# Compression of the cached pages spread over the prompt attention, one half-group copy of VectorE in every other round

## The chip, the cores and the metric

One core of one Trainium2 chip. The time is the device time of one execution in microseconds (us), the median of several runs. Engines: PE is TensorE (PEld its weight loads), DVE is VectorE, ACT is ScalarE, POOL is GpSimd, SP is SyncE; SPq and ACTq are the queues on which SP and ACT issue DMAs.

## The reference, cut to what matters

The program is one step of a two-layer decoder for a prompt of 1024 tokens and 8 sampled sequences of 4 tokens with 8192 cached positions each. The second layer is native sparse attention (NSA) with three branches: compressed, selected, sliding window.

```python
def nsa_compress(k, pe, phi1, phi2):
    nc = L // NSA_BLOCK                       # blocks of 64 positions
    kb = k[:, :nc * NSA_BLOCK].reshape(B, nc, NSA_BLOCK, G, d) + pe[None, None, :, None, :]
    kb = kb.transpose(0, 1, 3, 2, 4).reshape(B, nc, G, NSA_BLOCK * d)
    return jax.nn.silu(kb @ phi1) @ phi2
...
old = cache_kv[li, page_table, :, 0:2].reshape(B, PAST_LEN, 2, G, d)
kcb = nsa_compress(kc_all, pe_k, phi1_k, phi2_k)
vcb = nsa_compress(vc_all, pe_v, phi1_v, phi2_v)
...
o = gate[:, :, 0] * o_cmp + gate[:, :, 1] * o_sel + gate[:, :, 2] * o_win
```

For the samples, 8 x 64 pages of 128 positions are compressed: of each page the first 1 KB of every row (k_cmp and v_cmp, two heads of 64 numbers) is read, 128 KB a page and 64 MB in all. The results, `kcT` and `vc`, are used only by the sample attention. The prompt has its own 16 blocks, and its three branches for 16 heads are computed over 8 tiles of 128 queries.

## The kernel before, in words

The second layer runs in five stages, with a barrier of all engines after each: `odd_projection`, `compress`, `nsa_prompt`, `nsa_sample`, `odd_output`. Matmuls of 32-bit numbers stand twice in the trace for each one of the program.

`compress` (L2165 to L2314) first does the bias and the prompt's own blocks (128 and 256 matmuls of the program), then the cached pages in 16 waves. A wave takes 32 pages: they land in groups of 8 (six groups of room, loads on SP's and ACT's queues in turn, L2161), DVE reorders each group with two copies, keys and values (`flatten`, L2289), and PE multiplies with `phi` in 256 matmuls (`hidden`, L2198), each of 64 rows by 64 columns, four at a time on the quarters of the array. ACT's silu (L2215) closes the wave, and after every two waves `products` (L2264, L2266) multiply by `phi2` for one sequence. Two buffers of ordered pages (`flat`) and two sets of banks let wave n+1 be prepared during wave n.

`nsa_prompt` (L2346 to L2695) goes through 256 rounds `v`. Two rounds are a pair `u` (two heads, one tile of queries, one of the branches selected or window), and 16 pairs are all of one pair of heads. They go by their count of key blocks, ascending in the first, third, ... pair of heads (1,1,2,2,3,3,4,4 and then 5,5,5,5,5,6,7,8), descending in the others. Below, a half is 16 rounds: a small half has the eight pairs of 1 to 4 blocks, a large one the others. PE does in a round:

```python
for ci in range(len(chunks(v))): turn(v, ci)              # transposes of the exponents, L2505
for u, x in issued(v): scores(u, x)                       # of pair u + 2, L2496
for ci in range(len(chunks(v - 1))): weighted(v - 1, ci)  # times the values, L2519
```

DVE adds the position bias and takes the minimum (`biased`, L2637, two pairs ahead, as the scores), and closes a pair (`finish`, L2645 to L2653). ACT takes the exponents two rounds ahead (L2576) and copies the transposes out of PSUM (L2585). The compressed branch (`cmp`) goes by quads of heads, one quad ahead. POOL makes the bias table of each pair of heads (L2481). SP loads the bias base, all queries and the table of the compressed branch at the start of the stage, then issues the copy of the old window rows to `o_nsa_win_sample` (4 MB from memory to memory) and the 17 loads of tables for the next stage (`load_tables`, L2332 to L2340). The output of the prompt stays in SBUF (`oall`) until `odd_output` multiplies it with `z` (L3440).

## Time and profile before

| | us |
|---|---|
| median of 3 runs (2993.09 to 3001.28) | 2996.16 |
| the profiled execution's own time | 2976.68 |
| its span, first to last instruction | 2974.9 |

| engine | busy us | share of the span |
|---|---|---|
| PE | 2526.7 | 85% |
| PEld | 1635.2 | 55% |
| DVE | 1267.3 | 43% |
| ACT | 874.8 | 29% |
| POOL | 141.9 | 5% |

Shares are over stages with different limits, so each stage has to be read by itself: where its engines are idle, what ended that, and what its DMA queues do. "issue" as what ended an idle time means that the engine waited for nothing that the profile shows. Instructions themselves come to PE by a DMA queue of their own (q8 in the profile, 231 packets and 3.78 MB in the whole run; PE and PEld have 28,824 records each).

### The profile page before, as it was taken

The numbers are of one execution on the slowest core, as the hardware profiler recorded it, in microseconds if no ns is written. First come the engines' busy times: TensorE is split into PE (matmuls) and PEld (weight loads), VectorE is DVE, ScalarE is ACT, GpSimd is POOL, SyncE is SP. The second block draws the span as 40 slices with busy tenths as digits, with TensorE's granted clock in tenths as the row PEclk, the third lists the DMA queues.
The fourth block names the chain that finished last, engine by engine and source line by source line (L and its number), as shares of the span: only waits on it lengthen the run. The fifth ranks groups of instructions, "written<-read, shape, count | busy, mean of one in ns | idle before, by whom it ended". The sixth has DMA issues, their size and how long they took to land. (4 is left out here: it accounts for less than half of the span.)

```text
span 2974.9 us, 76189 instructions
## 1 busy us (share of the span) xinstructions
PE 2526.7 (85%) x28824; PEld 1635.2 (55%) x28824; DVE 1267.3 (43%) x3366; ACT 874.8 (29%) x2098; POOL 141.9 (5%) x233
## 2 busy tenths in 40 slices
PE   6999888899996359989999766569999997888878
PEld 4556455566664344445555755556676664555534
DVE  2121355545553832111110444435656654666633
ACT  1111344433332210010100000036766774444400
POOL 0000000011110100000000000000000001122100
PEclk9999999999998669989999778889999998998989
DMA  4000200077764332151104677630000004776732
GB/s 181 24 15 13 70 1 1 24 228 224 233 205 105 38 116 80 54 222 48 38 31 125 205 236 246 198 144 2 2 2 2 2 2 143 218 223 216 230 115 76
DMA packets 312632, 322.60 MB, mean 108 GB/s; under 512 B 72283, under 2 KB 289547, under 8 KB 311820
## 3 DMA queue, kind: packets, MB, share of 16 engines
q1 hardware_dynamic: 225116, 233.99, 25.2%
q10 hardware_dynamic: 87152, 83.73, 9.2%
q8 instruction: 231, 3.78, 0.5%
q14 instruction: 133, 1.09, 0.1%
HBM read 290.57 MB, written 30.27 MB: 108 GB/s over the span
## 5 line engine op out<-in xcount | busy, mean ns | idle before, releaser
L2198 PE MATMUL bank<-cm_room 64*64 64x64 f32 x8192 | 168.3, 248 | 111.5 <-issue 111.4
L2021 PE MATMUL bank<-cm_room 128*128 128x512 f32 (+3 forms) x576 | 226.9, 555 | 0.0
L2198 PEld LDWEIGHTS bank<-cm_room 64*64 64x64 f32 x8192 | 157.9, 161 | 121.1 <-issue 121.0
L2585 ACT ACTIVATE np_pT<-bank 128x512 f32<-128x512 f32 (+3 forms) x384 | 164.0, 461 | 134.1 <-PE bank L2505 134.1
L2519 PEld LDWEIGHTS bank<-kv,np_pT 128*64 128x64 f32 x4224 | 143.8, 137 | 104.4 <-ACT np_pT L2585 87.7
L2289 DVE COPY cm_room<-cm_room 128x1024 f32<-128x1024 f32 x128 | 126.7, 1053 | 160.4 <-DMA cm_room<-cache_nsa_kv 107.3
L2576 ACT ACTIVATE np_p<-np_p,np_nmax 128x640 f32<-128x640 f32 (+7 forms) x256 | 187.5, 732 | 0.3 <-DVE np_nmax L2637 0.3
L313 PE MATMUL bank<-ev_hT,ev_w 128*128 128x384 f32 (+1 forms) x576 | 176.4, 466 | 6.1 <-ACT zaT L256 6.1
L2519 PE MATMUL bank<-kv,np_pT 128*64 128x64 f32 x4224 | 179.2, 228 | 0.1
L2505 PE MATMUL bank<-ident,np_p 128*128 128x128 f32 x1056 | 171.8, 286 | 2.8 <-ACT np_pcT L2596 1.0
L2021 PEld LDWEIGHTS bank<-cm_room 128*128 128x128 f32 (+1 forms) x576 | 104.6, 183 | 118.5 <-issue 107.6
L2496 PE MATMUL bank<-kT,np_q 64*128 64x512 f32 (+3 forms) x768 | 165.5, 508 | 0.0
L953 PE MATMUL bank<-ident,ms_pg 128*128 128x128 f32 x1024 | 132.6, 281 | 31.2 <-DMA ms_pg<-cache_mla 23.0
L2637 DVE CUSTOM_DVE_ANT_0 np_p<-bank,np_tab 128x128 f32<-128x128 f32 (+3 forms) x256 | 102.7, 438 | 117.8 <-PE bank L2496 109.3
L313 PEld LDWEIGHTS bank<-ev_hT,ev_w 128*128 128x128 f32 x576 | 109.7, 193 | 65.9 <-ACT zaT L256 6.5
L953 PEld LDWEIGHTS bank<-ident,ms_pg 128*128 128x128 f32 x1024 | 114.3, 143 | 47.4 <-DMA ms_pg<-cache_mla 27.9
L2505 PEld LDWEIGHTS bank<-ident,np_p 128*128 128x128 f32 x1056 | 112.5, 141 | 21.5 <-issue 2.0
L1102 ACT ACTIVATE ms_kT<-bank 128x512 f32<-128x512 f32 x128 | 75.6, 597 | 162.8 <-PE bank L953 119.1
L1150 DVE COPY ms_kT<-bank 128x512 f32<-128x512 f32 x128 | 88.4, 691 | 74.9 <-PE bank L953 74.0
L2637 DVE CUSTOM_DVE_ANT_0 np_p<-bank,np_tab,np_nmax 128x512 f32<-128x512 f32 x128 | 91.0, 748 | 63.3 <-PE bank L2496 63.3
L2040 PE MATMUL bank<-cm_room 128*128 128x384 f32 (+1 forms) x384 | 115.3, 460 | 0.0
L3379 PE MATMUL bank<-wo_odd,oo_mT 128*128 128x512 f32 x256 | 112.0, 595 | 0.0
(514 smaller groups left out, 3793.8 us busy)
## 6 DMA issues: line engine op xcount, KB each, us to landing
ms_pg<-cache_mla SPq DMA_DIRECT2D x388, 144.0 KB, 2.6
ns_pg<-cache_nsa_kv SPq DMA_DIRECT2D x320, 128.0 KB, 2.6
cm_room<-cache_nsa_kv ACTq DMA_DIRECT2D x268, 128.0 KB, 3.3
cm_room<-cache_nsa_kv SPq DMA_DIRECT2D x244, 128.0 KB, 3.4
ns_pg<-cache_nsa_kv ACTq DMA_DIRECT2D x192, 128.0 KB, 3.0
ms_pg<-cache_mla ACTq DMA_DIRECT2D x124, 144.0 KB, 3.4
ev_w<-w_in_even SPq DMA_DIRECT2D x8, 768.0 KB
cm_room<-w_in_odd SPq DMA_DIRECT2D x24, 256.0 KB, 6.9
```

The lines of the kernel that those rows point to most:

```text
L313: t = nc.tensor.matmul(bank[:, f, :widths[x3]], w[:, k, col:col + P], hT[:, x3 % 2, k, :widths[x3]], start=k == 0, stop=k == KD - 1)
L953: t = nc.tensor.transpose(bank[:, f, j * P:(j + 1) * P], pg[slot // 4][:, GP * (slot % 4) + j, k * P:(k + 1) * P], c["ident"][:])
L2021: t = nc.tensor.matmul(bank[:n, f, 0:hi - lo], hT[:, i // 3 % 2, k, at:at + n], wt[:, k, lo:hi], start=k == 0, stop=k == KD - 1)
L2040: t = nc.tensor.matmul(bank[:, f, :widths[x3]], wq[:, k, e * P:(e + 1) * P], hT[:, x3 % 2, k, :widths[x3]], start=k == 0, stop=k == KD - 1)
L2198: t = nc.tensor.matmul(out(blk)[kind * HD:(kind + 1) * HD], phi[blk * BLK:(blk + 1) * BLK, kind, x, :], rows(kind, blk, x), start=x == 0, ...
L2289: t = nc.vector.tensor_copy(flat[:, n % 2, kind, :, :, at:at + BP], land[:, m % NLAND, :, kind * KVW:(kind + 1) * KVW].rearrange("p j (g x ...
L2496: t = nc.tensor.matmul(bank[:, 2 * (g % 2) + r, 0:(hi - lo) * P], q[rows, hp, i * P:(i + 1) * P], keys[rows], start=True, stop=True)
L2505: t = nc.tensor.transpose(bank[:, f, (b - lo) * P:(b - lo + 1) * P], p[:, v % NPS, b * P:(b + 1) * P], c["ident"][:])
L2519: t = nc.tensor.matmul(o_ps(v)[half:half + HD], pT[:, slot, at:at + HD], kv[:, b0 + b, col:col + HD], start=b == 0 and x == 0, stop=b == n ...
L2576: nc.scalar.activation(p[:, v % NPS, :width(v)], p[:, v % NPS, :width(v)], ACT.Exp, bias=nmax[:, last, v % NST:v % NST + 1], scale=-1.0, a ...
L2585: nc.scalar.activation(pT[:, g % NPT, :(hi - lo) * P], bank[:, f, :(hi - lo) * P], ACT.Copy).then_inc(S["evA"], 1)
L2637: V.tensor_tensor_reduce(out=p[:, v % NPS, lo * P:hi * P], in0=bank[:, 2 * (g % 2) + r, 0:(hi - lo) * P], in1=tab[:, hp % 2, r, t0 * P:(t0 ...
```

## The change

`compress` keeps only the bias and the prompt's own blocks, as `compress_prompt`. The 16 waves go into `nsa_prompt`, one in each half. In rounds 2, 3, 5, 6, 8, 9, 11 and 12 of a half DVE does one reordering copy (keys or values of 8 pages); in round 15 PE waits until the pair before the current one is finished, does the 256 matmuls of the wave into the upper half of the banks in which outputs are summed, and waits for its silu. `products` of a sequence follow in round 3 of the next pair of heads, through the ring of banks of the transposes, and DVE copies their two results out. The loads of all pages are on SP's queue, two groups of room, which lie in parts of `kv` that are free by then; a group is asked for when the one two before it is ordered.

To make room, only 3 of the 8 pairs of heads have their queries in SBUF at a time, outputs go to memory (`o_scratch`) by pairs of heads and come back in `odd_output`, and the bias tables of POOL are gone: the queries are divided by the head's slope, and DVE's and ACT's instructions multiply by it. The copy of the window rows and the tables' loads stand behind the last outputs on SP's queue.

```diff
-        wt = place(KD * ODD_TOK).rearrange("p (k n) -> p k n", k=KD)
+        kept = PHI_EL // ODD_TOK
+        wt_kept = early["phi"][:, 0:kept * ODD_TOK].rearrange("p (k n) -> p k n", k=kept)
+        wt_rest = place((KD - kept) * ODD_TOK).rearrange("p (k n) -> p k n", k=KD - kept)
+
+        def wt(k, lo, hi):
+            return wt_kept[:, k, lo:hi] if k < kept else wt_rest[:, k - kept, lo:hi]
...
-        soon = 20
-        assert at >= PHI_EL + soon * 2 * KVW
...
-                phi_pages(nc, act, mybir.EngineType.Activation, a, c, early, 0, 16)
-                phi_pages(nc, act, mybir.EngineType.Activation, a, c, early, 16, soon)
...
...
-NLAND = 6
 CP = DB * NPAGE
-ROOM_EL = PHI_EL + NLAND * BP * PW + 2 * UP * PW + 512
...
+ROOM_EL = 29440
...
-def phi_pages(nc, eng, kind, a, c, early, lo, hi):
-
-    land = phi_room(early)[1]
-    _, pages = nc.values_load_multi_w_load_instructions(c["pages"][0:1, lo:hi], engines=[kind], min_val=0, max_val=POOL - 1)
-    for m, page in enumerate(pages, lo):
-        slot = m // BP % NLAND
-        eng.dma_start(land[:, slot, m % BP, :], a["cache_nsa_kv"][0, ds(page, 1)].rearrange("a p k g d -> (a p) (k g d)")[:, 0:PW]).then_inc(early["s_page"][slot], 16)
-
...
-def compress(nc, a, d, c, o, early):
-
-    kv, kcT, vc, kcp, vcp = (o[k] for k in ("kv", "kcT", "vc", "kcp", "vcp"))
+def compress_prompt(nc, a, d, c, o, early):
+
+    kv, kcp, vcp = (o[k] for k in ("kv", "kcp", "vcp"))
...
-        def hidden(out, rows):
-
-            for x in range(HD):
-                for kind in range(2):
-                    for blk in range(2):
-                        t = nc.tensor.matmul(out(blk)[kind * HD:(kind + 1) * HD], phi[blk * BLK:(blk + 1) * BLK, kind, x, :], rows(kind, blk, x),
-                                             start=x == 0, stop=x == HD - 1)
-            return t
...
-            @block.sync
-            def _(sp):
-                for m in range(0, NU * NB, 2):
-                    load(sp, SP, m)
-
...
-                for n in range(NU):
-                    pe.wait_ge(S["flat"], NB * (n + 1))
-                    if n >= 2:
-                        pe.wait_ge(S["hid"], n - 1)
-                    hidden(lambda blk: bank[:, 2 * (n % 2) + blk, 0:2 * UP],
-                           lambda kind, blk, x: flat[blk * BLK:(blk + 1) * BLK, n % 2, kind, x].rearrange("p g j -> p (g j)")).then_inc(S["acc"], 1)
-                    if n >= 2 and n % 2 == 0:
-                        products(n // 2 - 1)
...
-                def flatten(n):
-
-                    if n >= 2:
-                        dve.wait_ge(S["acc"], n - 1)
-                    for m in range(NB * n, NB * (n + 1)):
-                        dve.wait_ge(s_page[m % NLAND], 16 * BP * (m // NLAND + 1))
-                        at = m % NB * BP
-                        for kind in range(2):
-                            t = nc.vector.tensor_copy(flat[:, n % 2, kind, :, :, at:at + BP], land[:, m % NLAND, :, kind * KVW:(kind + 1) * KVW].rearrange("p j (g x) -> p x g j", g=NG))
-                        t.then_inc(S["flat"], 1)
...
+def nsa_prompt(nc, a, d, c, o, early):
+
+    kv, kT2, gate, kcp, vcp = (o[k] for k in ("kv", "kT2", "gate", "kcp", "vcp"))
+    kcT, vc = o["kcT"], o["vc"]
+    phi, phi2, bias = phi_view(early), early["phi2"], early["bias"]
+    NU, NB, NQ3 = CP // UP, UP // BP, 3
     bank = c["bank"]
...
-        q = sb("np_q", [P, NHP, SEQ])
+        q = sb("np_q", [P, NQ3, SEQ])
+        ob = sb("np_ob", [P, NQ3, NTILE, P])
         base = sb("np_base", [P, BT])
-        tab = sb("np_tab", [P, 2, 2, BT])
-        cbias = sb("np_cbias", [P, NH, NTILE, NC])
+        cbias = sb("np_cbias", [P, NTILE, NC])
+        flat = sb("np_flat", [P, 2, HD, NG, UP])
+        hid = sb("np_hid", [P, 2, 2, NG, NPAGE])
+        land = [kv[:, :, 0:PW].rearrange("p j (k n) -> p j k n", k=2), kv[:, :, PW:3 * PW].rearrange("p j (k n) -> p j k n", k=2)[:, :, :, 0:KVW]]
...
+        def burst(v):
+
+            return v // 16 if v % 16 == 15 else None
+
+        FLAT = (2, 3, 5, 6, 8, 9, 11, 12)
+
+        def closing(v):
+
+            return v // 32 - 1 if v % 32 == 3 and v >= 32 else None
+
...
+            b = closing(v)
+            if b is not None:
+                order.extend([(("kc", b), "D"), (("vc", b), "D")])
+        order.extend([(("kc", DB - 1), "D"), (("vc", DB - 1), "D")])
...
+                def queries(hp):
+
+                    if hp >= NQ3:
+                        sp.wait_ge(S["sc"], g0[per * (hp - NQ3 + 1)])
+                    sp.dma_start(q[:, hp % NQ3, :], d["qT"][hp * P:(hp + 1) * P, 0:SEQ]).then_inc(s_q[hp % NQ3], 16)
+
+                def outputs(hp):
+
+                    sp.wait_ge(S["o"], 2 * per * (hp + 1))
+                    sp.dma_start(d["o"][:, hp * P:(hp + 1) * P].rearrange("(i p) n -> p i n", p=P), ob[:, hp % NQ3]).then_inc(s_ob[hp % NQ3], 16)
+
+                def pages(m):
+
+                    if m >= 2:
+                        sp.wait_ge(S["flat"], 2 * (m - 1))
+                    _, at = nc.values_load_multi_w_load_instructions(c["pages"][0:1, m * BP:(m + 1) * BP], engines=[mybir.EngineType.SP], min_val=0, max_val=POOL - 1)
+                    for j, page in enumerate(at):
+                        sp.dma_start(land[m % 2][:, j], a["cache_nsa_kv"][0, ds(page, 1)].rearrange("a p k g d -> (a p) k (g d)")[:, 0:2]).then_inc(s_land[m % 2], 16)
+                queries(0)
+                queries(1)
+                sp.dma_start(cbias[:].rearrange("p i n -> p (i n)"), a["c_cbias"]).then_inc(s_tab, 16)
                 sp.dma_start(base[:], a["c_base"]).then_inc(s_base, 16)
...
+                queries(2)
+                for m in range(NU * NB):
+                    pages(m)
+                    if m % 8 == 1 and 1 <= m // 8 <= NHP - NQ3:
+                        queries(m // 8 - 1 + NQ3)
+                    if m % 8 == 2 and m >= 10:
+                        outputs(m // 8 - 1)
+                outputs(NHP - 1)
 
...
-            @block.gpsimd
-            def _(pool):
-                pool.wait_ge(s_base, 16)
-                for hp in range(NHP):
-                    if hp >= 2:
-                        pool.wait_ge(S["mx"], 2 * g0[per * (hp - 1)])
-                    for x in range(2):
-                        nc.gpsimd.tensor_scalar(tab[:, hp % 2, x, :], base[:], -SLOPES[2 * hp + x], 1.0, ALU.mult, ALU.mult).then_inc(S["bias"], 1)
...
+                def hidden(n):
+
+                    pe.wait_ge(S["flat"], 2 * NB * (n + 1))
+                    for x in range(HD):
+                        for kind in range(2):
+                            for blk in range(2):
+                                rows = slice(blk * BLK, (blk + 1) * BLK)
+                                t = nc.tensor.matmul(bank[kind * HD:(kind + 1) * HD, 6 + blk, ACC:ACC + 2 * UP], phi[rows, kind, x, :], flat[rows, kind, x].rearrange("p g j -> p (g j)"),
+                                                     start=x == 0, stop=x == HD - 1)
+                    t.then_inc(S["acc"], 1)
...
+                def products(b):
+
+                    pe.wait_ge(S["hid"], 2 * b + 2)
+                    f = ring.fill(pe, S, ("kc", b))
+                    for half in range(2):
+                        for gg in range(NG):
+                            t = nc.tensor.matmul(bank[gg * HD:(gg + 1) * HD, f, half * NPAGE:(half + 1) * NPAGE], phi2[:HD, :], hid[:HD, b % 2, half, gg, :], start=True, stop=True)
+                    t.then_inc(S["tr"], 1)
+                    f = ring.fill(pe, S, ("vc", b))
+                    for half in range(2):
+                        for gg in range(NG):
+                            t = nc.tensor.matmul(bank[:NPAGE, f, (2 * half + gg) * HD:(2 * half + gg + 1) * HD], hid[HD:, b % 2, half, gg, :], phi2[HD:, :], start=True, stop=True)
+                    t.then_inc(S["tr"], 1)
+
...
+                    if burst(v) is not None:
+                        pe.wait_ge(S["o"], v - 1)
+                        hidden(burst(v))
+                        pe.wait_ge(S["hid"], burst(v) + 1)
...
-                        nc.scalar.activation(sc[:, :, :, 0:NC], sc[:, :, :, 0:NC], ACT.Exp).then_inc(S["ce"], 1)
+                        for x in range(QUAD):
+                            t = nc.scalar.activation(sc[:, x, :, 0:NC], sc[:, x, :, 0:NC], ACT.Exp, scale=SLOPES[QUAD * quad + x])
+                        t.then_inc(S["ce"], 1)
...
+                def silu(n):
+
+                    b, half = divmod(n, 2)
+                    act.wait_ge(S["acc"], n + 1)
+                    if b >= 2:
+                        act.wait_ge(S["tr"], ring.place["vc", b - 2] + 1)
+                    nc.scalar.activation(hid[:, b % 2, :, :, half * UP:(half + 1) * UP], bank[:, 6:8, ACC:ACC + 2 * UP].rearrange("p h (g j) -> p h g j", g=NG),
+                                         ACT.Silu, bias=bias[:]).then_inc(S["hid"], 1)
...
-                        V.tensor_tensor_reduce(out=p[:, v % NPS, lo * P:hi * P], in0=bank[:, 2 * (g % 2) + r, 0:(hi - lo) * P], in1=tab[:, hp % 2, r, t0 * P:(t0 + hi - lo) * P],
-                                               scale=1.0, scalar=-NEG if x == 0 else nmax[:, 0, v % NST:v % NST + 1], op0=ALU.add, op1=ALU.min,
+                        V.tensor_tensor_reduce(out=p[:, v % NPS, lo * P:hi * P], in0=bank[:, 2 * (g % 2) + r, 0:(hi - lo) * P], in1=base[:, t0 * P:(t0 + hi - lo) * P],
+                                               scale=SLOPES[2 * hp + r], scalar=-NEG if x == 0 else nmax[:, 0, v % NST:v % NST + 1], op0=ALU.add, op1=ALU.min,
                                                accum_out=nmax[:, x, v % NST:v % NST + 1]).then_inc(S["mx"], 1)
...
+                def flatten(v):
+
+                    n, k = v // 16, FLAT.index(v % 16)
+                    if n >= 1 and k == 0:
+                        dve.wait_ge(S["acc"], n)
+                    m, kind = NB * n + k // 2, k % 2
+                    if kind == 0:
+                        dve.wait_ge(s_land[m % 2], 16 * BP * (m // 2 + 1))
+                    at = m % NB * BP
+                    V.tensor_copy(flat[:, kind, :, :, at:at + BP], land[m % 2][:, :, kind, :].rearrange("p j (g x) -> p x g j", g=NG)).then_inc(S["flat"], 1)
+
+                def compressed(b):
+
+                    f = ring.full(dve, S, ("kc", b))
+                    V.tensor_copy(kcT[:, b, :], bank[:, f, 0:P]).then_inc(S["evD"], 1)
+                    f = ring.full(dve, S, ("vc", b))
+                    V.tensor_copy(vc[:, b].rearrange("p h n -> p (h n)"), bank[:NPAGE, f, 0:2 * KVW]).then_inc(S["evD"], 1)
...
+                    if v % 16 in FLAT:
+                        flatten(v)
...
+                    if seq[j] != SAMPLE:
+                        sp.dma_start(ob[:, k], d["o"][tok0:tok0 + n, :]).then_inc(s_ob[k], 16)
...
-                        src = oall[:, seq[j], :]
+                        src = ob[:, j % NX]
+                        dve.wait_ge(s_ob[j % NX], 16 * sum(seq[i] != SAMPLE for i in range(j % NX, j + 1, NX)))```

Three places show the order. First DVE early in the loop of `nsa_prompt` (first ascending half, pair `u` = 1; np_tab or np_base is the bias, np_p the exponents' buffer, oall or np_ob the output, np_flat the ordered pages; a line of "..." leaves out the same two rows for the second head). Before:

```order
L2637 ISA np_p,np_nmax<-bank,np_tab 128x256
L2637 ISA np_nmax 128x1
...
L2645 RECIPROCAL np_coef<-np_den 128x2
L2647 TENSOR_TENSOR np_coef<-np_coef,gate 128x2
L2653 SCALAR_TENSOR_TENSOR oall<-bank,np_coef,oall 128x64 x2
L2637 ISA np_p,np_nmax<-bank,np_tab 128x384
```

and in the changed kernel:

```order
L2623 ISA np_p,np_nmax<-bank,np_base 128x256
L2623 ISA np_nmax 128x1
...
L2631 RECIPROCAL np_coef<-np_den 128x2
L2633 TENSOR_TENSOR np_coef<-np_coef,gate 128x2
L2639 SCALAR_TENSOR_TENSOR np_ob<-bank,np_coef,np_ob 128x64 x2
L2676 COPY np_flat<-kv 128x128x8 x2
L2623 ISA np_p,np_nmax<-bank,np_base 128x384
```

Rounds 2 and 3 put two copies between the end of a pair and the next bias step; the pairs `u` = 2, 3, 5 and 6 have one each, `u` = 4 has two.

Second, PE in the changed kernel at round 15 of the first half (L2444 transposes, L2435 scores, L2458 times the values; cm_phi is `phi`):

```order
L2444 MATMUL bank<-ident,np_p 128x128 x4
L2435 MATMUL bank<-kT,np_q 128x512 x2
L2497 MATMUL bank<-np_flat,cm_phi 64x64 x256
L2458 MATMUL bank<-kv,np_pT 64x64 x8
L2444 MATMUL bank<-ident,np_p 128x128 x5
```

The 256 matmuls of the wave stand in one piece between the round's scores and its weighted sum.

Third, SP at the loop's start before:

```order
L2462 DMA np_base<-c_base 128x1152
L2465 DMA np_q<-qT_scratch 128x1024 x2
L2467 DMA np_cbias<-c_cbias 128x2048
L2465 DMA np_q<-qT_scratch 128x1024 x6
L2469 DMA o_nsa_win_sample<-state_nsa_win 8x8x16256
L2332 DMA nt_qall<-qT_scratch 64x8x32 x2
L2335 DMA nt_calibi<-c_calibi 64x128 x2
```

and SP at the loop's end in the changed kernel:

```order
L2399 DMA kv<-cache_nsa_kv 128x2x128
L2391 DMA o_scratch<-np_ob 128x8x128
L2414 DMA o_nsa_win_sample<-state_nsa_win 8x8x16256
L2229 DMA nt_qall<-qT_scratch 64x8x32 x2
L2232 DMA nt_calibi<-c_calibi 64x128 x2
L2232 DMA nt_bonus<-c_bonus 64x129 x2
```

The window rows' copy and the tables moved from ahead of the loop to behind the last output, which waits for the loop's last pair.

## Rows read from the trace of the kernel before

**Rows 1.** Windows, by stage: stretch, its us, engines' busy us (number), clock, DMA

```profile
core 0: us, PE busy (x) PEld busy (x) DVE busy (x) ACT busy (x) POOL busy (x), PEclk, DMA share, GB/s
1638.90:1668.00 29.10, 28.67 (x776) 28.34 (x776) 14.08 (x16) 0.46 (x2) 0.00 (x0) 0.50 0.65 203
1668.00:1953.20 285.20, 169.90 (x8321) 160.26 (x8320) 118.76 (x149) 5.89 (x16) 0.00 (x0) 0.84 0.67 210
1953.20:1981.10 27.90, 14.59 (x168) 14.04 (x168) 6.64 (x15) 4.90 (x7) 4.60 (x4) 0.53 0.80 316
1981.10:2478.00 496.90, 493.44 (x6556) 338.58 (x6552) 301.34 (x1307) 353.07 (x918) 13.79 (x12) 1.00 0.02 6
```

**Rows 2.** Timeline of PE in compress: start, us, PE line op x number [idle before]

```profile
1903.02 2.09 PE L2198 MATMUL bank<-cm_room 64*64 64x64 f32 x128 [1.77 <-issue]
...
1912.15 2.09 PE L2198 MATMUL bank<-cm_room 64*64 64x64 f32 x128 [3.02 <-issue]
...
1935.64 2.10 PE L2198 MATMUL bank<-cm_room 64*64 64x64 f32 x128 [1.20 <-issue]
...
1946.61 2.10 PE L2198 MATMUL bank<-cm_room 64*64 64x64 f32 x128 [1.38 <-issue]
```

**Rows 3.** Windows over the last waves and over two waves earlier

```profile
1932.00:1949.00 17.00, 10.76 (x647) 10.00 (x639) 0.74 (x4) 0.60 (x2) 0.00 (x0) 1.00 0.02 5
1898.00:1918.00 20.00, 10.36 (x636) 9.82 (x638) 8.50 (x12) 0.37 (x1) 0.00 (x0) 1.00 0.68 213
```

**Rows 4.** Timeline of PE at the first wave, behind the bias's slow matmuls

```profile
1638.94 13.67 PE L2236 MATMUL bank<-cm_pe,cm_room 64*64 64x1 f32 x253 [5.13 <-PEq L1854]
...
1667.12 0.43 PE L2246 MATMUL bank<-cm_hidp,cm_phi 64*64 64x32 f32 x4 [0.39 <-ACT cm_hidp L2225]
...
1668.01 5.83 PE L2198 MATMUL bank<-cm_room 64*64 64x64 f32 x250
1675.46 2.10 PE L2198 MATMUL bank<-cm_room 64*64 64x64 f32 x128 [1.62 <-issue]
```

**Rows 5.** Groups of DVE in compress's waves: line, xcount, busy us, mean ns, idle before

```profile
L2289 DVE COPY cm_room<-cm_room 128x1024 f32<-128x1024 f32 x114 | 112.8, 1054 | 151.1 <-DMA cm_room<-cache_nsa_kv 98.1 <-PE bank L2198 53.0
```

**Rows 6.** Windows over halves of the loop: ascending small, ascending large, descending small

```profile
2110.90:2132.30 21.40, 21.40 (x242) 13.34 (x239) 15.53 (x73) 15.91 (x46) 0.00 (x0) 1.00 0.01 2
2132.30:2172.50 40.20, 40.20 (x529) 26.85 (x528) 24.51 (x98) 28.91 (x65) 2.31 (x2) 1.00 0.01 2
...
2216.20:2237.10 20.90, 20.90 (x326) 15.12 (x321) 12.08 (x66) 15.79 (x56) 2.30 (x2) 1.00 0.01 2
```

**Rows 7.** Waits in nsa_prompt: who waited for whom, us, times, longest

```profile
PEld bank L2519 <- ACT np_pT L2585: 87.7, 136, 0.8
...
PE bank L2530 <- DMA np_q<-qT_scratch: 9.5, 1, 9.5
...
DVE np_p L2637 <- POOL np_tab L2481: 4.5, 3, 1.5
```

**Rows 8.** Timeline of SP's queue at the start of nsa_prompt

```profile
1958.71 0.87 SPq L2469 DMA_DIRECT2D o_nsa_win_sample<-state_nsa_win  x1
...
1963.66 23.57 SPq L2335 DMA_DIRECT2D nt_calibi<-c_calibi  x2
1987.27 1.24 SPq L2335 DMA_DIRECT2D nt_bonus<-c_bonus  x2
...
1995.68 0.46 SPq L2340 DMA_DIRECT2D nt_one<-c_sel  x1
```

**Rows 9.** Windows over the stretch in which the window rows' copy runs

```profile
1970.00:1986.00 16.00, 11.65 (x170) 9.61 (x170) 4.70 (x23) 7.30 (x22) 0.00 (x0) 0.71 0.52 219
```

**Rows 10.** Timelines of SP's queue and ACT in compress

```profile
1858.79 4.08 SPq L2161 DMA_DIRECT2D cm_room<-cache_nsa_kv  x8
...
1948.77 0.37 ACT L2215 ACTIVATE cm_hid<-bank,cm_bias 128x128 f32<-128x128 f32 x1 [14.35 <-PE bank L2198]
```

**Rows 11.** DMA issues in the page: KB each, us to landing

```profile
cm_room<-cache_nsa_kv SPq DMA_DIRECT2D x244, 128.0 KB, 3.4
```

**Rows 12.** The chain that ended last, at the start of odd_output: start, us, what

```profile
2834.41 3.83 DMA oo_z<-z_scratch
```

194 lines of the change are left out of this document (78 added, 116 removed).

## The prediction

> **What bounds the kernel now.** I read the windows by stage first [rows 1]. The waves over the cached pages take 285.2 us, the loop of the prompt attention 496.9 us. In the loop PE is busy 493.4 us at the full clock and DMA moves 6 GB/s; DVE is busy 301.3 us, ACT 353.1 us. In the waves DMA moves 210 GB/s, and PE is busy only 169.9 us. So a memory stage could lie beside a matmul stage, if it is memory that bounds the waves.
>
> It is not memory alone, and this decides the case. The timeline of PE [rows 2] shows the waves in bursts of 128 recorded matmuls of 2.1 us, 16.4 ns each, with idle time before each that the profile puts down to nothing ("issue"). A wave has 512 such records, four bursts. While pages load, the bursts start 4.6 us apart ((1912.15 - 1903.02) / 2). The last waves have no more loads: DMA moves 5 GB/s [rows 3], the pages are ordered, and yet the bursts start 3.66 us apart ((1946.61 - 1935.64) / 3), the clock being full. 128 matmuls and their 128 weight loads are 256 instructions, and the queue that brings instructions moved 3.78 MB in 231 packets, 16 KB each, for 57,648 records of PE and PEld, 250 a packet. So a burst is one packet of instructions, and PE starves for its own instructions: the loop's matmuls are few and long and never show it. A wave costs PE not 4 x 2.1 = 8.4 us but nearly four fetches, wherever it stands.
>
> **The change, part by part.**
>
> *The page stage goes: -283 us.* The waves' stretch is 285.2 us [rows 1]; what follows the prompt's own blocks is some 2.5 us of copies and barrier, which stay.
>
> *Sixteen waves on PE inside the loop: +214 us.* PE waits for pages no more, but PE is the busy engine of the loop, so its time adds. The code ahead of a wave is slow (6556 records in 496.9 us, 9.7 us a packet), so one packet is ready beyond the current one: the wave starts in the current, goes over into the ready one, and waits for three more. That is 2.1 + 3 x 3.66 = 13.1 us, 210 us in all. In small halves the page load asked for in round 12 can still run; one fetch in each at 4.6 instead of 3.66 us is under 1 us, I take 4 us together. Bounds: 16 x 8.4 = 134 us if no fetch were seen, and 285 us if each wave cost what it costs today. I take 214 since rows 2 have just this work with idle DMA.
>
> The Trainium skill ("Runtime: NRT & Kernel Launch", Instruction fetch mechanics) says that the sequencer fetches the next 16 KiB block of 256 instructions while it executes the current one, and that fetching is hidden by the issue of instructions. The block agrees with the packets here; that it is hidden does not, by rows 2 and 3. The page also gives PE a larger store, of 2048 instructions, which would hold a wave of 1024 whole, and the sum would then take the lower bound.
>
> *Both ends of each wave: +5 us.* Ahead of it PE waits for DVE to finish the pair before, some 0.5 us; behind it for the silu (0.37 us [rows 10]; PE stood 0.39 us at the like place in the own blocks [rows 4]), another 0.5 us: 16 us. Against it, in the loop PE's weight loads wait 87.7 us for ACT's copies [rows 7], 0.34 us a round. Behind a wave ACT is done with two of them: 16 x 0.7 = 11 us back.
>
> *Products and their banks: +13 us.* Sixteen matmuls for each of 8 sequences, some 0.7 us by the 0.43 us of four records [rows 4], 6 us; and DVE's two copies sit between the bank ring's fills seven times. A fill for the next transposes then waits for DVE, about 1 us: 7 us. Bounds 3 and 25.
>
> *DVE's 128 copies: +52 us.* A copy takes 1.054 us [rows 5], 8.4 us in every half, all in rounds 2 to 12. In large halves DVE is busy 24.5 of 40.2 us [rows 6]; 8.4 us more fit, and I take 0.5 us a half for their lumps. In ascending small halves it is busy 15.5 of 21.4 us. Its 5.9 us idle spread over eight pairs, and only six of them have copies: 4.4 us, so 4 us don't fit. DVE can't catch up during the wave either, since the scores for its next bias step come behind it. In descending ones the idle is 8.8 us (20.9 - 12.1), three quarters of which is 6.6, so 1.8 us don't fit. Then the pages: the group of round 8 is asked for after round 3. Eight issues take 4.1 us [rows 10], a page lands 3.4 us after its issue [rows 11], and reading eight page numbers comes before, say 1.7 us: 9.2 us. Five rounds and two copies are 5 x 1.34 + 2.1 = 8.8 us, and the next group queues behind on the one SP queue: 2 us of waiting in each small half, and 2 more in ascending ones for lumps where two copies follow each other. I take 8 us for each of 4 ascending small halves, 4 us for each descending one, 0.5 us for the 8 large: 52 us. Bounds: if all idle time could be used, 4 x 2.5 = 10 us; if none, 128 x 1.054 = 135 us. I stay nearer the low end, since most copies stand in halves with room.
>
> *The tail on SP: +31 us.* Before, the window rows' copy was issued at 1958.7 and hidden under the loop; the queue took nothing more until 1987.3, and the last table went out at 1996.1 [rows 8]. It moved about 219 GB/s [rows 9], 19 us for its 4.06 MB. Now both stand behind the last outputs, and those wait for the loop's last pair; SP then waits for the copy, and all engines for SP. From the end of the loop: outputs 0.5, issue 0.9, copy 19 with 2 of latency, then the tables' 8.9 us (1987.27 to 1996.14): 31 us. Bounds: the copy alone, 19 us, and 37 us, the stretch as it was. Nothing hides it: the next stage starts behind the barrier.
>
> *Start of the loop's stage: -7 us.* Queries come first and the compressed branch's table is a sixteenth, so the first matmul waits some 3 us less of 9.5; the 4.5 us of waits for POOL's tables go [rows 7]. The exponent in four pieces instead of one costs 0.5 us once ahead of the loop and hides later.
>
> *Output stage: +3 us.* The first tiles wait for another 512 KB each beside z, which took 3.83 us with its latency [rows 12]; 1.3 us for each of two tiles, then loads run ahead.
>
> At nothing: the split scaling of the queries in `odd_projection` (DVE waits for PE there), 16 silus on ACT (28.9 of 40.2 us busy even in a large half), stores of the outputs and loads of queries during the loop (DMA is idle). If ACT's or DMA's cover went, it would be 16 x 0.37 = 6 us, and a few us of slower fetches.
>
> Sum: -283 + 214 + 5 + 13 + 52 + 31 - 7 + 3 = +28 us. On the profiled execution's own 2976.7 us that makes 3005; the median of the runs shown, 2996.2, lies 19.5 us above it, and the same sum on it gives **3024 us**, slower by 0.9%. The stage that vanishes was itself bound by PE's fetches, so most of it comes along, and what would be gained goes to VectorE in the small halves and to the tail.
>
> **The rivals.**
>
> 1. *Instructions are there in time* (chance 0.12). Between the waves PE has over 20 us of slow code in which packets could be fetched ahead; from four packets held in store, a wave sees no fetch. Then it is 8.4 us, 134 instead of 214, and the time is 2944. The page of the Trainium skill named above would have it so. For it: nothing in the loop measures a fast burst behind slow code with DMA idle. Against it: the bias's matmuls took 13.7 us for 253 records, slow code too, and the first wave still stopped after 250 records [rows 4].
>
> 2. *VectorE's copies vanish in its idle time* (0.15): 10 instead of 52 us gives 2982. For it: DVE is busy only 301 of 497 us, and it runs two pairs ahead. Against it: the small halves' 5.9 us. It decides if the loads of pages keep up.
>
> 3. *Waves cost what they cost today* (0.12). Page loads fall into them and the clock drops: it was 0.84 in the stage [rows 1], though 1.00 in the last two waves [rows 3]. With 285 instead of 214 us the time is 3095. With copies that hide nothing it is 3107 (0.05).
>
> 4. *It evens out* (0.16): tail 19, copies 30, ends and products 10 give 2996 - 283 + 214 + 10 + 30 + 19 - 4 = 2982 to, with half of that saved, 3000.
>
> My forecast has 0.40, spread from 3000 to 3050.
>
> **How the numbers follow.** About 0.3%, 9 us, is what a measurement of this kernel tells from no change. Faster by more than that (below 2987): rival 1, most of rival 2, a little of 4: 0.25. Within: the rest of 2 and 4 and the lower edge of the forecast, 0.17. Slower: 0.58. The range must leave out at most 2 in 10: I take 2950 to 3080, which cuts off rival 1's full gain and the worst of rival 3. The forecast's own range is 3000 to 3050.
>
> **What the changed profile would show.** The page stage gone, its own-block part still about 29 us. In the loop, 16 pieces of 512 records of the new line, each 12 to 14 us from first to last, with idle time put down to "issue" between bursts of 128; 8.4 us would be rival 1, 17 rival 3. Large halves 13 to 15 us longer than 40.2, ascending small ones some 22 us longer than 21.4, with DVE waiting for `kv`'s pages and PE's scores waiting for DVE. Between the loop's last pair and the next stage's first instruction, some 33 us with nothing but SP's queue and the window rows' copy; without that gap the tail's term is wrong. If the large halves grow by more than 16 us, copies hurt there too, and the sum is too low.

## The result and the profile after

| | before | changed |
|---|---|---|
| median of 4 runs each | 2994.62 | 3062.79 |
| lowest and highest | 2981.03 to 3001.28 | 3054.5 to 3073.48 |
| the profiled execution's own time | 2976.68 | 3067.44 |
| its span | 2974.9 | 3065.6 |

The changed kernel takes 1.0236 times as long, 95% interval 1.0203 to 1.0268: 68 us slower where 28 were forecast. The profiled execution of before lies 18 us under its median and that of the change 5 us above, so between the two profiles stand 91 us; they say where the time is, and overstate it by some 20.

Windows of the changed kernel, by stage (start of the loop's stage, loop, tail, sample stage, output stage; columns as in [rows 1]):

```profile
1671.40:1696.60 25.20, 15.06 (x168) 14.53 (x168) 6.65 (x15) 5.17 (x10) 0.00 (x0) 0.52 0.53 173
1696.60:2536.10 839.50, 690.62 (x14875) 508.96 (x14872) 420.82 (x1449) 402.07 (x974) 0.00 (x0) 0.90 0.30 88
2536.10:2568.40 32.30, 0.27 (x7) 0.13 (x3) 0.74 (x4) 0.00 (x0) 0.00 (x0) 0.54 0.46 164
2568.40:2921.90 353.50, 280.41 (x3432) 171.12 (x3432) 215.22 (x545) 142.88 (x361) 65.55 (x65) 0.89 0.70 217
2921.90:3065.60 143.70, 125.33 (x394) 60.21 (x394) 50.86 (x74) 11.94 (x28) 0.00 (x0) 0.93 0.36 128
```

The page stage is gone: the loop begins at 1696.6 instead of 1981.1. The loop takes 839.5 us instead of 496.9 [rows 1], 342.6 more. PE's busy time in it grew by 197 us, and the rest, 145 us, is idle time that the loop did not have. The granted clock fell from 1.00 to 0.90, so part of the 197 us is no new work. The same 1056 transposes show it, first before, then changed (line, count, busy us, mean ns, idle before):

```profile
L2505 PE MATMUL bank<-ident,np_p 128*128 128x128 f32 x1056 | 171.8, 286 | 2.8 <-ACT np_pcT L2596 1.0
...
L2444 PE MATMUL bank<-ident,np_p 128*128 128x128 f32 x1056 | 184.3, 301 | 18.9 <-DVE kcT L2681 15.4
```

In a stretch of the changed loop at clock 1.00 (1746.8 to 1797.8) one takes 284 ns, as before; in one at 0.50 (1910.7 to 1934.4) it takes 447 ns.

The same by halves, one ascending small, ascending large, descending large and descending small half. [Rows 6] answer to the first, second and fourth: 21.40, 40.20 and 20.90 us. The line ahead of the four is the third, the large descending half, in the kernel before.

```profile
2172.50:2216.20 43.70, 43.04 (x599) 31.42 (x598) 24.43 (x99) 28.50 (x68) 0.00 (x0) 1.00 0.01 2
...
1941.00:1987.60 46.60, 40.09 (x912) 28.50 (x908) 27.53 (x98) 25.18 (x57) 0.00 (x0) 1.00 0.32 93
1987.60:2043.50 55.90, 48.38 (x1002) 38.38 (x999) 23.35 (x76) 25.01 (x52) 0.00 (x0) 0.88 0.26 78
2043.50:2108.90 65.40, 51.57 (x1156) 38.47 (x1151) 35.47 (x126) 35.24 (x96) 0.00 (x0) 0.97 0.29 85
2108.90:2153.00 44.10, 35.19 (x714) 24.05 (x715) 20.00 (x69) 16.34 (x45) 0.00 (x0) 0.77 0.41 119
```

The large ascending half grew by 15.7 us, as much as a wave with its ends. The small ones grew by 25.2 and 23.2 us, so about 10 and 8 us went beside the wave. The large descending half grew by 21.7 us, though the forecast took 16 us as the most for a large half and more as a sign that its sum is too low. Its round 3 has products, and it grows by as much where pages and copies are cut (e14: 20.6 us), so the copies are not what it shows.

One wave on PE's timeline (as [rows 2]):

```profile
2210.79 2.66 PE L2497 MATMUL bank<-np_flat,cm_phi 64*64 64x64 f32 x164
2214.50 2.09 PE L2497 MATMUL bank<-np_flat,cm_phi 64*64 64x64 f32 x128 [1.05 <-issue]
2218.80 2.10 PE L2497 MATMUL bank<-np_flat,cm_phi 64*64 64x64 f32 x128 [2.20 <-issue]
2222.27 1.61 PE L2497 MATMUL bank<-np_flat,cm_phi 64*64 64x64 f32 x92 [1.38 <-issue]
```

It is 13.1 us from first to last and has the stops for code (idle time that ends with "issue") that the forecast wanted. This one is among the shortest; the groups of the whole loop give the mean (line, count, busy us, mean ns, idle before):

```profile
L2497 PE MATMUL bank<-np_flat,cm_phi 64*64 64x64 f32 x8192 | 152.6, 236 | 99.9 <-issue 71.2 <-DVE np_ob L2639 28.5
...
L2676 DVE COPY np_flat<-kv 128x1024 f32<-128x1024 f32 x128 | 133.3, 1052 | 40.7 <-DMA kv<-cache_nsa_kv 40.6
...
L2590 ACT ACT_TABLE_LOAD x16 | 20.5, 1283 | 0.3
...
L2549 ACT ACT_TABLE_LOAD x15 | 19.2, 1283 | 0.3
```

Sixteen waves are 152.6 + 71.2 = 223.8 us, 14.0 each: the stops are 71 us where the forecast had 214 - 134 = 80, and the busy part is 153 us where 16 x 8.4 = 134 were forecast. Ahead of them PE waited 28.5 us for VectorE's `finish`. VectorE itself waited 40.6 us for pages. And a line that the forecast had not thought of: each silu loads a table on ScalarE, 1.283 us, and the next exponential loads its own again.

The waits of the loop, in part (who waited for whom, us, times, longest):

```profile
DVE np_flat L2676 <- DMA kv<-cache_nsa_kv: 40.6, 14, 4.9
...
ACT np_p L2549 <- DVE np_nmax L2623: 33.1, 14, 5.4
...
PE bank L2497 <- DVE np_ob L2639: 28.5, 8, 6.7
...
PE bank L2444 <- DVE kcT L2681: 15.4, 7, 2.7
```

Behind the loop, SP's queue (timeline):

```profile
2536.76 0.88 SPq L2414 DMA_DIRECT2D o_nsa_win_sample<-state_nsa_win  x1
...
2539.20 18.23 SPq L2232 DMA_DIRECT2D nt_calibi<-c_calibi  x2
...
2564.86 0.45 SPq L2237 DMA_DIRECT2D nt_one<-c_sel  x1
2568.44 0.40 SPq L2831 DMA_DIRECT2D ns_win<-state_nsa_win  x1
```

That is the tail as forecast: 32 us from the last output to the next stage, 30 more than before.

### The profile page after: what moved, and what is told of

It reads as the page before. It is cut to its first block and busy times, and to the rows that moved or that the text cites. A ratio compares the mean times of both kernels' runs of the same rounds, so it can differ in the third digit from the quotient of the medians.

```text
span 3065.6 us, 76238 instructions
## 1 busy us (share of the span) xinstructions
PE 2546.2 (83%) x28824; PEld 1640.4 (54%) x28824; DVE 1255.1 (41%) x3358; ACT 919.1 (30%) x2142; POOL 123.7 (4%) x217
## 5 line engine op out<-in xcount | busy, mean ns | idle before, releaser
L2497 PE MATMUL bank<-np_flat,cm_phi 64*64 64x64 f32 x8192 | 152.6, 236 | 99.9 <-issue 71.2
L2623 DVE CUSTOM_DVE_ANT_0 np_p<-bank,np_base 128x128 f32<-128x128 f32 (+3 forms) x256 | 102.4, 438 | 311.4 <-PE bank L2435 311.1
L2458 PEld LDWEIGHTS bank<-kv,np_pT 128*64 128x64 f32 x4224 | 152.8, 144 | 127.6 <-ACT np_pT L2558 82.4
L2458 PE MATMUL bank<-kv,np_pT 128*64 128x64 f32 x4224 | 189.8, 235 | 19.2 <-DVE np_ob L2639 9.7
L2497 PEld LDWEIGHTS bank<-np_flat,cm_phi 64*64 64x64 f32 x8192 | 143.7, 150 | 116.0 <-issue 80.8
L2444 PE MATMUL bank<-ident,np_p 128*128 128x128 f32 x1056 | 184.3, 301 | 18.9 <-DVE kcT L2681 15.4
L2549 ACT ACTIVATE np_p<-np_p,np_nmax 128x640 f32<-128x640 f32 (+7 forms) x256 | 187.5, 732 | 33.5 <-DVE np_nmax L2623 33.1
L2435 PE MATMUL bank<-kT,np_q 64*128 64x512 f32 (+3 forms) x768 | 178.5, 544 | 10.6 <-DVE np_nmax L2623 10.6
L2676 DVE COPY np_flat<-kv 128x1024 f32<-128x1024 f32 x128 | 133.3, 1052 | 40.7 <-DMA kv<-cache_nsa_kv 40.6
L313 PEld LDWEIGHTS bank<-ev_hT,ev_w 128*128 128x128 f32 x576 | 108.3, 190 | 64.3 <-ACT zaT L256 6.5
L2444 PEld LDWEIGHTS bank<-ident,np_p 128*128 128x128 f32 x1056 | 120.4, 148 | 39.9 <-issue 18.1
L2025 PE MATMUL bank<-cm_phi,cm_room 128*128 128x512 f32 (+3 forms) x288 | 118.2, 553 | 0.0
L2025 PE MATMUL bank<-cm_room 128*128 128x512 f32 (+3 forms) x288 | 117.0, 549 | 0.0
L2881 ACT ACTIVATE ns_kT<-bank 128x512 f32<-128x512 f32 x128 | 75.1, 588 | 127.4 <-PE bank L2962 64.1
## 6 DMA issues: line engine op xcount, KB each, us to landing
kv<-cache_nsa_kv SPq DMA_DIRECT2D x512, 128.0 KB, 2.3
ns_pg<-cache_nsa_kv SPq DMA_DIRECT2D x320, 128.0 KB, 2.8
ns_pg<-cache_nsa_kv ACTq DMA_DIRECT2D x192, 128.0 KB, 3.4
ev_w<-w_in_even SPq DMA_DIRECT2D x8, 768.0 KB, 10.8
```

What stands on the lines that cost most here:

```text
L313: t = nc.tensor.matmul(bank[:, f, :widths[x3]], w[:, k, col:col + P], hT[:, x3 % 2, k, :widths[x3]], start=k == 0, stop=k == KD - 1)
L2025: t = nc.tensor.matmul(bank[:n, f, 0:hi - lo], hT[:, i // 3 % 2, k, at:at + n], wt(k, lo, hi), start=k == 0, stop=k == KD - 1)
L2435: t = nc.tensor.matmul(bank[:, 2 * (g % 2) + r, 0:(hi - lo) * P], q[rows, hp % NQ3, i * P:(i + 1) * P], keys[rows], start=True, stop=True)
L2444: t = nc.tensor.transpose(bank[:, f, (b - lo) * P:(b - lo + 1) * P], p[:, v % NPS, b * P:(b + 1) * P], c["ident"][:])
L2458: t = nc.tensor.matmul(o_ps(v)[half:half + HD], pT[:, slot, at:at + HD], kv[:, b0 + b, col:col + HD], start=b == 0 and x == 0, stop=b == n ...
L2497: t = nc.tensor.matmul(bank[kind * HD:(kind + 1) * HD, 6 + blk, ACC:ACC + 2 * UP], phi[rows, kind, x, :], flat[rows, kind, x].rearrange("p ...
```

## The experiments

"Loop" is the window from the first scores to the last `finish`, 839.5 us in the changed kernel. The kernel before ran from 2974 to 3004 us over all its runs. So the kernels that ran once (e2 to e7, e9, e10, e13, e14 and e16) are read by their loops, and differences of under about 10 us there are not relied on; that 10 us is a guess, since no loop was profiled twice. The kernels of e2 to e6 and of e14 leave out or change part of the work, as the texts ahead of them say, and their sampled rows are not the reference's.

**First: tail, copies, waves, tables.** The tail's DMAs go behind the second batch of pages.

```diff
                     pages(m)
+                    if m == 1:
+                        sp.dma_start(a["o_nsa_win_sample"]..., a["state_nsa_win"]...).then_inc(s_win, 16)
+                        load_tables(sp, a, d, o["tables"])
```

> The window-row copy and the 17 table loads are issued on SP right behind the pages of batch 1 instead of behind the last output. My theory (the tail's term, 31 us in the forecast, and the trace of the changed kernel shows 32 us between the loop's last VectorE instruction at 2536.3 and the first of the sample stage at 2568.4): that gap closes to about 3 us and the time falls by 28 to 32 us, to about 3033. Some 2 to 4 us of page landing late in the first half are allowed for. Rival: the 4.2 MB or so of rows and tables push the pages of the first three halves back, VectorE waits for them there, and half or more of the gain is lost: a fall of 15 us or less, with VectorE's wait for kv in the first halves grown from some 3 us each to over 5.

Measured: 3050.69 us, 1.0216 of before (1.0183 to 1.025). Loop and first half:

```profile
1698.90:2549.00 850.10, 695.25 (x14867) 513.92 (x14868) 420.80 (x1449) 402.22 (x974) 0.00 (x0) 0.89 0.30 90
1698.90:1760.10 61.20, 37.00 (x774) 26.04 (x774) 24.27 (x92) 20.77 (x58) 0.00 (x0) 0.80 0.38 122
```

The tail shrank to 6.5 us as expected, but the loop grew by 10.6, all in the first half, where VectorE waited 15.0 us at once for pages behind the window rows' 4 MB. The ratio hardly moved: of 26 us the profile shows 15 left, the ratio's step from 1.0236 to 1.0216 some 6, which is within the two intervals. The term of the forecast is right; put at this place, the transfer holds up the pages. The rival was nearer.

Copies cut to a 64th (`flat[:, kind, 0:1, ...]`, with one memset of `flat` ahead of the loop):

> VectorE's 128 copies keep their places, waits and counts, but each copies one of 64 elements of a head (16 columns instead of 1024), the rest of the flat tile being zeroed once ahead of the loop; the compressed keys are therefore not the reference's. Waves, pages, silus and products are as in the changed kernel (loop 839 us in its profile). Theory 1, the copies are what the forecast mis-sized (52 us in the sum, but the halves grew by some 112 us beyond waves and their ends): the loop shortens by 90 to 115 us, to 725 to 750, PE's waits for VectorE ahead of the waves of descending small halves (6 us each) vanish. Theory 2, the copies cost the 52 us and the other 60 are the fallen TensorE clock and ScalarE's table loads: the loop shortens by 45 to 60 us, to 780 to 795, and the clock in the small halves stays at 0.80 to 0.88.

Waves cut to one step (`for x in range(1)` in `hidden`):

> The waves are cut to one of 64 steps (4 program matmuls in place of 256); copies, pages, silus with their table loads, products and all waits stay; the hidden layer is therefore not the reference's. Theory 1 (costs add): the loop shortens by the 224 us that the waves take in the profile and by nothing else, from 839 to about 615, still some 118 us over the loop before. Theory 2 (the clock that the waves' instruction-bound stretches lose is a cost of its own): with the clock back at 1.00 the loop shortens by 240 to 280 us, to 560 to 600. Theory 3 (VectorE catches up in the waves, so copies hide under them): without waves less than 200 us comes back, and the loop stays above 640.

Silu replaced (`ACT.Silu` by `ACT.Exp`):

> The 16 silus of the waves use the exponential in their place, which the trace shows in the same table as the loop's other ScalarE work (31 table loads of 1.28 us in the loop of the changed kernel, 40 us of ScalarE); the hidden layer is not the reference's. Theory 1: the second load of each wave lies ahead of an exponential that PE waits for, and the first partly ahead of the silu: the loop shortens by 16 to 35 us. Theory 2: ScalarE has slack of more than 1.3 us at every wave's end and the loads come early: less than 6 us.

Measured, the loops of the three in this order (each from its own profile):

```profile
1705.90:2500.20 794.30, 680.09 (x14870) 501.44 (x14869) 312.69 (x1449) 401.21 (x974) 0.00 (x0) 0.92 0.32 93
```

```profile
1700.80:2353.40 652.60, 564.21 (x6804) 384.06 (x6804) 421.12 (x1449) 403.66 (x974) 0.00 (x0) 0.87 0.38 111
```

```profile
1695.30:2524.70 829.40, 682.24 (x14871) 503.34 (x14870) 420.71 (x1448) 362.22 (x943) 0.00 (x0) 0.91 0.30 89
```

The copies cost 45 us, not 90 or more: theory 2 of e2. Taking the waves out gave back 187 us of the 224 that they take, which is theory 3's number but not its reason. PE's waits for VectorE are nearly the same with waves and without (65 and 62 us), so nothing shows VectorE to catch up in a wave. PE's waits for silus grew from 7.5 to 23.7 us, since no wave hides the table load ahead of them any more, and the clock fell further, to 0.87. The loop of e4 is 10 us shorter, between the two theories and at the edge of what one run can tell; PE's idle time in it fell by 1.7 us only. ScalarE's busy time fell by the whole 40 us, but most of that was slack.

e3 also showed something small. Where PE stops, the clock follows; two stretches of 3.5 us in its third half:

```profile
1794.50:1798.00 3.50, 0.79 (x19) 0.68 (x14) 3.30 (x8) 0.00 (x0) 0.00 (x0) 1.00 0.00 0
1798.00:1801.50 3.50, 3.50 (x41) 2.99 (x40) 1.23 (x8) 1.68 (x4) 0.00 (x0) 0.59 0.39 122
```

In the first PE waits, 2.7 us of it for VectorE to empty a bank of `products`, in the second it works at 0.59 of the clock.

**Second: pages, clock, another engine for the copies.** In e5 `pages(m)` returns at once for m >= 2. In e6 each wave takes 16 steps of 256 columns. In e7 the copies move:

```diff
-                    if v % 16 in FLAT:
-                        flatten(v)
...
+            @block.gpsimd
+            def _(pool):
+                for m in range(NU * NB):
+                    if m % NB == 0 and m:
+                        pool.wait_ge(S["acc"], m // NB)
+                    pool.wait_ge(s_land[m % 2], 16 * BP * (m // 2 + 1))
+                    for kind in range(2):
+                        nc.gpsimd.tensor_copy(flat[:, kind, :, :, at:at + BP], land[m % 2]...).then_inc(S["flat"], 1)
```

> Only the pages of the first two batches are loaded (16 of 512); the 128 copies, waves and everything else stay, and copy those two batches again and again, so the compressed keys are not the reference's. In the changed kernel VectorE waits 40.6 us in 14 stretches for pages to land; with copies cut to 1/64 it still waited 35.8 us in 11, and the waves of descending small halves still began 4 to 7 us after PE was ready. Theory 1 (the landings are what is late there): those waits and the 28.5 us that PE waits ahead of four waves vanish, and the loop shortens by 30 to 45 us, from 839 to about 800. Theory 2 (VectorE's wait comes out of its slack, PE waits there for the order of VectorE's work): under 15 us. If in addition the fetch of PE's code competes with the pages' transfers, the waves shorten from 14.0 to under 13.2 us each.

```profile
1701.40:2477.10 775.70, 675.01 (x14872) 496.61 (x14872) 420.33 (x1449) 402.09 (x974) 0.00 (x0) 0.94 0.04 11
```

```profile
L2497 PE MATMUL bank<-np_flat,cm_phi 64*64 64x64 f32 x8192 | 141.4, 226 | 69.6 <-issue 58.0 <-DVE np_ob L2639 11.2
```

64 us less, more than theory 1 asked. Waves fell to 141.4 + 58.0 = 199.4 us, 12.5 each: 24 us of the 64 are shorter waves, 11 in busy time, by the higher clock, and 13 in stops for code. That pages delay PE's code is not shown by this: with the copies cut, the stops are 62.9 us with pages (e2) and 65.9 without (e14). PE's wait for `finish` fell by 17 us. This is the largest single cost that the cuts found beside the waves.

> Each wave keeps its place and about its time on PE, but takes 64 program matmuls of 256 columns instead of 256 of 64 columns, so PE isn't short of code and stays dense; the hidden layer is not the reference's. A 64x256 record takes 0.19 us and a 64x512 one 0.30 in the trace, so such a wave should take 12.5 to 14.5 us. Theory 1 (the clock's fall comes from the code-starved waves, and it costs in the rounds behind them): the clock stays at 0.97 or above in all halves, and besides the waves the loop shortens by 15 to 40 us. Theory 2 (the clock falls because PE waits for its neighbours at the ends of the waves and in small halves, not through code): the small halves stay below 0.90, and the rest of the loop moves by less than 8 us.

```profile
1693.30:2425.60 732.30, 652.79 (x8726) 438.72 (x8727) 421.07 (x1449) 401.75 (x974) 0.00 (x0) 0.92 0.34 100
```

```profile
1771.58 7.14 PE L2497 MATMUL bank<-np_flat,cm_phi 64*64 64x256 f32 x128
```

The wave took 7.14 us at full clock, not 12.5 to 14.5: I had estimated it from the scores' rows, whose tiles are 64x128; here four 64x64 quadrants of the array take turns, 56 ns a record. The waves fell by 97.6 us (126.2 in all), the loop by 107.2, so 10 us beside them. Small halves stayed at 0.80 to 0.92 of the clock. So theory 2 holds better: the clock falls because PE waits at its neighbours, and the stops for code cost little beside the waves themselves. e14 below says the same from the other side: its waves stop for 65.9 us, nearly as before, and its clock is 0.96.

> The 128 copies go from VectorE to GpSimd, which is idle in the loop; same tiles, same counts, pages wait only there. Theory 1 (VectorE's queue is what the copies cost, 45 us by the run with copies cut to 1/64, and the landing waits that stand ahead of VectorE's other work are 30 us more): the loop falls from 839 to 760 to 790 us. Rival (the wait moves along: GpSimd's copy of 1024 elements takes 2 us or more, VectorE's own work slows by sharing SBUF with it, and the copies end later than today in small halves): the loop falls by less than 25 us or grows, with PE's wait for np_flat ahead of waves.

```profile
1709.00:2481.00 772.00, 667.41 (x14874) 493.38 (x14872) 341.32 (x1320) 401.01 (x974) 239.80 (x124) 0.95 0.32 94
```

```profile
L2430 POOL COPY np_flat<-kv 128x1024 f32<-128x1024 f32 x124 | 241.2, 1983 | 519.1 <-PE bank L2507 374.5 <-DMA kv<-cache_nsa_kv 144.6
```

GpSimd needs 1983 ns for what VectorE does in 1052, and yet the loop is 67 us shorter. Eight copies a half are 16 us, and it now stands still for pages alone: it waited 145 us for them, and PE waited 4.3 us for it. Theory 1.

> As the run with copies on GpSimd, and in addition the window-row copy and the table loads are issued on SP behind the pages of batch 6 (a half of large pairs) instead of behind the last output. Run e1 gained 27 us at the tail and lost 11 in its first half, where the 4 MB copy held up pages by 15 us. Here the half is a large one and only GpSimd waits for pages: 24 to 27 us less than the run with copies on GpSimd alone, thus 2.95 to 2.99 ms in all if that run gives 45 to 75 us, level with the kernel before (2980) or up to 30 us under it. Rival: the transfer holds the second half's wave as it did the first's, and 10 us or more of it is lost again.

Measured: 3000.58 us, 1.0043 of before (1.0027 to 1.006); the tail is gone, but the half with the 4 MB copy took 71.1 us instead of 53.5 in e7, so the rival is right on that part: PE waited 13.4 us at once for GpSimd's copies ahead of the wave of this half.

**Third: products, and the wave in pieces.** In e9 the two copies of `compressed(b)` go to ScalarE (`"D"` to `"A"` in the ring's order, `ACT.Copy` for `V.tensor_copy`). In e10 the wave is two pieces, here on top of e7:

```diff
+                    if v % 16 == 13:
+                        pe.wait_ge(S["o"], v - 1)
+                        hidden(v // 16, 0)
                     if burst(v) is not None:
                         pe.wait_ge(S["o"], v - 1)
-                        hidden(burst(v))
+                        hidden(burst(v), 1)
```

> The only edit to the changed kernel: the two copies that take a sequence's compressed keys and values out of the bank ring go from VectorE to ScalarE (16 copies in all). The trace of the changed kernel shows PE's transposes waiting for VectorE's copy of kcT 15.4 us in 7 stretches of up to 2.7 us. In run e3, without waves, the windows of a descending large half show PE busy 0.79 of 3.5 us there and the clock at 0.59 in the next 3.5 us. Theory 1 (each of the 7 stalls costs its length and as much again in refilling and at half clock): the loop shortens by 18 to 35 us, from 839 to about 812, nearly all in halves 2, 4, 6 and so on, in which products stand in round 3. Theory 2 (the stall is short and slack takes it, as my forecast of 7 us for all seven had it): under 10 us.

```profile
1692.40:2515.90 823.50, 691.64 (x14872) 508.13 (x14871) 417.47 (x1435) 406.60 (x988) 0.00 (x0) 0.90 0.31 89
```

16 us less, between the theories. The first three large halves with products shrank by 4 to 8 us and the last by 2, the small ones with products by at most 1.4, and PE's wait for `kcT` of 15.4 us became 0.9. The clock stayed at 0.90 and PE's busy time at 691 us, so the gain is the length of the stalls and no more.

> Against run e7 (copies on GpSimd, loop 772 us, waves 13.1 us each): the wave is cut in two, the 128 program matmuls of the keys in round 13 and the 128 of the values in round 15, each into its own half of the partitions. Theory 1 (PE starves only once it has used up the code that was fetched ahead, about 256 matmul records or two packets, and the gaps of 4 to 5 us in a wave are that): each piece has at most one gap, a wave takes 9 to 10.5 us in all, and the loop shortens by 35 to 60 us, to about 725. Rival 1 (two kinds share the array side by side, and one kind alone runs at half the pace): pieces of 6.5 to 7 us, no change within 10 us. Rival 2 (the two rounds between the pieces are too short to fetch two packets at 3.66 us each in small halves): gain of 1.5 to 2.5 us a wave, 25 to 40 us.

```profile
1726.75 7.68 PE L2506 MATMUL bank<-np_flat,cm_phi 64*64 64x64 f32 x256
```

No stop inside a piece but one of 0.7 us in 32, and yet 7.68 us a piece, 30 ns a record instead of 16.4. That is rival 1's mechanism, but costlier than it said: the loop grew from 772.0 to 809.0 us.

> All together: copies on GpSimd (e7: loop 67 us shorter), split wave (as the run before), products' copies on ScalarE, and the tail's transfers in SP's slack inside the loop: the 4 MB window copy in eight pieces of 508 KB behind the second page batch of the half that follows a large one, where SP waits for the wave anyway, the table loads behind the second of them. By sums: run e8 stands at 1.0043 of the kernel before with 11 us lost to its window copy; without that loss 1.0006; the split gives 25 to 60 us, the products 15 to 30. Theory: 2905 to 2950 us, 1.5 to 3% under the kernel before. Rival: PE is so close to its own busy time in the loop (about 620 us with the waves) that the parts don't add, and less than 25 us of them comes: 2965 to 2985.

Measured: 3015.38 us, 1.0106 (1.006 to 1.0152), above both ranges. The pieces by kind cost what the other remedies gave.

> As run e11 in all but the way the wave is cut: round 13 takes the first block of every page (both kinds, 128 program matmuls, rows 0 to 63 of the array), round 15 the second. Run e10 showed that the code gaps vanish in pieces of 256 records, but that a piece of one kind takes 7.68 us, 30 ns a record, where the undivided wave ran its bursts at 16.4 ns. Theory (the two kinds, which write to different columns of the array, run side by side; rows don't matter): a piece takes 4.2 to 4.4 us without a gap, a wave 8.6 instead of 15.8 to 16.1, and the time falls by 90 to 115 us against e11, to about 2910, some 2.5 to 3% under the kernel before. Rival (only matmuls that differ in rows and in columns run side by side): pieces of 7.7 us again, and the time stays at 3005 to 3025.

Measured: 3072.75 us, 1.0273 (1.0244 to 1.0303), loop 883.3 us. The rival's pieces of 7.7 us, but not its time; what it missed is in the descending small halves:

```profile
1881.04 13.92 PE L2510 MATMUL bank<-np_flat,cm_phi 64*64 64x64 f32 x256 [4.16 <-POOL np_flat L2434]
...
1881.00:1895.00 14.00, 13.96 (x258) 13.87 (x260) 0.00 (x0) 0.00 (x0) 0.00 (x0) 0.50 0.54 160
```

This piece begins at half clock and stays there to its end, 13.92 us at 0.50, though PE is busy 13.96 of 14.00 us. Most pieces that begin at full clock take 7.68.

**Fourth, what was still open.** In e13, on the changed kernel, each piece takes two quadrants on a diagonal (`blk = kind ^ turn`). In e14 the cuts of e2 and e5 stand together. e15 is e11 with e13's pieces.

> The only edit to the changed kernel: the wave is cut in two pieces of 128 program matmuls, in rounds 13 and 15. The first takes keys of block 0 and values of block 1 in turn, the second values of block 0 and keys of block 1, so that neighbours still differ in rows and in columns of the array, as runs e10 and e12 showed they must to run side by side. Theory 1 (what the wave costs above 8.5 us is the fetch of its code, which rounds 13 and 14 now hide in large part): pieces of 4.2 to 4.6 us without a gap, 8.4 to 9.2 a wave instead of 14.0, and the loop shortens by 60 to 85 us, from 839 to about 765. Theory 2 (fetching 16 KiB packets is a rate over the whole half, so that gaps come back in the second piece or in the rounds behind it): the loop shortens by less than 35 us.

> Both cuts of runs e2 (copies of 1/64: loop 794) and e5 (only 16 of 512 pages loaded: loop 776) in one, against the changed kernel's 839; the compressed keys are not the reference's. Theory 1 (copies and page loads each cost on their own: 45 and 64 us): 839 - 109 = 730 us. Theory 2 (the copies cost nearly all through the wait for pages that stands ahead of them in VectorE's queue): near 770, hardly less than without pages alone. By the forecast's own terms, waves, ends and products alone would give 497 + 214 + 5 + 13 = 729.

> As run e11 (3015 us, 1.0106 of the kernel before), but the wave cut along the diagonal as in e13 instead of by kind, whose pieces took 15.8 to 16.1 us a wave. Theory: 8.6 us a wave, 16 x 7.3 = 117 us less, of which some is lost where GpSimd's copies are not done by round 13 of a small half: 2900 to 2940 us, 0.970 to 0.983 of the kernel before. Rival: the shorter waves leave less time for pages and copies in small halves, PE waits for np_flat there 5 us or more a half, and the time stays above 2960.

Measured for e13: pieces of 7.68 us again, loop 888.7, outside both theories; the explanation by rows and columns of e12's text falls. 66.5 us of this loop are PE's waits for VectorE's copies, since the first piece now stands in round 13, right behind the last of them. e15: 3032.61 us, 1.0123 (1.0085 to 1.0161), its rival, with 30.9 us of waits for GpSimd's copies. All that three cuts share is that a piece uses two of the four quadrants. Whether the quadrant or the accumulator in it must rest between two records was not tried. e14:

```profile
1693.70:2447.40 753.70, 660.73 (x14868) 488.72 (x14868) 312.84 (x1449) 400.90 (x974) 0.00 (x0) 0.96 0.04 11
```

It closes the account as a square of four loops: without both 753.7, pages alone 794.3, copies alone 775.7, both 839.5. Pages cost 41, copies 22, and each makes the other dearer by 23. Neither theory alone: the sum is 86 us. PE's idle time (loop less busy time) fell from 148.9 to 93.0 us, and its busy time by 30 us, though the matmuls are the same: the clock was 0.96 instead of 0.90.

Cut by steps, all four quadrants stay in turn (e16, on the changed kernel; e17, with all remedies):

```diff
-                    for x in range(HD):
+                    if part == 1:
+                        for kind in range(2):
+                            for blk in range(2):
+                                rows = slice(kind * HD, (kind + 1) * HD)
+                                t = nc.tensor.matmul(bank[rows, 6 + blk, ACC:ACC + 2 * UP], c["ident"][rows, rows], part0[rows, blk, :], start=True, stop=False)
+                    for x in range(part * HD // 2, (part + 1) * HD // 2):
```

> The only edit to the changed kernel: the wave is cut in two by its 64 steps, 32 in round 13 and 32 in round 15, each with all four quadrants of the array in turn. ScalarE copies the first piece's sums out (PE waits for it, 0.5 us as for the silu), and the second piece starts by adding them with four matmuls by the identity. Theory 1 (four quadrants in turn run side by side at 16.4 ns a record; the gaps were code fetch): pieces of 4.2 to 4.5 us without a gap, about 8.9 and 0.5 us in place of 14.0, and the loop falls from 839 to 760 to 785; small halves lose part of it, because the first piece now waits for the copies of round 12. Theory 2 (16.4 ns is reached only in long bursts): pieces of 6 us or more, loop not under 830.

```profile
1852.98 3.84 PE L2505 MATMUL bank<-np_flat,cm_phi 64*64 64x64 f32 x246
1857.90 0.39 PE L2505 MATMUL bank<-np_flat,cm_phi 64*64 64x64 f32 x10 [1.08 <-issue]
```

246 records in 3.84 us are 15.6 ns each: four quadrants give the pace back, and one stop is left. The stops of the loop fell from 71.2 to 32.7 us. But the loop is 830.7, only 9 us shorter, which one run does not tell from no change: the first piece now comes so soon behind the last copies that PE waits for them:

```profile
PE bank L2505 <- DVE np_flat L2691: 64.3, 16, 10.8
```

So 38 us of stops for code went, and 36 us more of waiting at the pieces (64.3 for copies instead of 28.5 for `finish`) came in their place.

> As e15 (3033 us, 1.0123 of the kernel before, waves of 16.6 us), with the wave cut by steps as in e16: copies on GpSimd, products' copies on ScalarE, tail's transfers in SP's slack. Theory: waves of 8.9 us and 0.5 us more of waiting, so 16 x 7.2 = 115 us less than e15: 2900 to 2935 us, 0.970 to 0.982 of the kernel before. Rival: in small halves the time goes into waiting for GpSimd's copies (22 us in e15), and the run ends between 2940 and 2985, level with the kernel before or under it by less than 1.5%.

Measured: 2980.15 us in 10 runs, 0.998 of before (0.9961 to 0.9999), loop 762.4. The rival: PE waits 19.9 us for GpSimd's copies and 34.1 for code.

> As e17 (2980 us, 0.998 of the kernel before, loop 762 us), but with the wave whole in round 15. Theory 1 (the split takes 2 us of code gaps from a wave in large halves and gives 1 us back in its second wait, in small halves nothing or less): the loop comes out within 10 us of e17's, 755 to 770, by e7's 772 less the 16 of e9 and some 0 to 11 of the spread window copy, and the time at 0.993 to 1.001 of the kernel before. Theory 2 (fetch gaps are what the loop lacks, 4 to 5 us a wave): the loop is 30 us or more longer than e17's, the time 1.008 or above.

Measured: **2965.16 us** in 9 runs, 0.9928 of before (0.9903 to 0.9952), the best of all: 21 us or 0.7% under the kernel before, a small gain but clear of its interval, and about 3% under the changed one. Its loop and its tail:

```profile
1699.70:2456.20 756.50, 661.62 (x14861) 490.53 (x14861) 346.39 (x1298) 403.48 (x984) 237.66 (x122) 0.95 0.35 102
2456.20:2462.60 6.40, 0.37 (x12) 0.23 (x5) 0.32 (x2) 0.62 (x2) 0.00 (x0) 0.56 0.27 84
```

Theory 1: with whole waves, which stop 63.8 us for code, the loop is 6 us shorter than with split ones, so the split gained nothing. Its edit beside e7 and e9 is that the window rows go out sequence by sequence where SP would wait for a wave anyway:

```diff
+        SLACK = (9, 13, 25, 29, 41, 45, 57, 61)
...
                     pages(m)
+                    if m in SLACK:
+                        b = SLACK.index(m)
+                        sp.dma_start(a["o_nsa_win_sample"][0, b, 0:WIN - DT]..., a["state_nsa_win"][0, b, DT:WIN]...).then_inc(s_win, 16)
+                    if m == SLACK[1]:
+                        load_tables(sp, a, d, o["tables"])
```

## Why the prediction was right in sign and wrong in size

Against the profiles' 91 us the sum had 28; 63 are missing, 59 of them in the loop (342.6 against 214 + 5 + 13 + 52 = 284).

**The step that failed is that the sum prices PE's waits by their length and all of PE's work at full clock.** Waves are taken at 16.4 ns a record, the old matmuls as unchanged, and no term stands for the clock, which only rival 3 has. Split the loop's growth into idle and busy time of PE. Idle, the forecast had 80 us of stops for code, 16 at the ends, 7 for products and 52 for copies and pages, less 11: 144 us. Measured are 145. Busy, it had 134 + 6 = 140 us, and measured are 197. So in sum the waits were right, and 57 of the 59 us are busy time, all but some 4 of them (products) work that took longer while the clock was down: the granted clock of the loop was 0.90 instead of 1.00, and the transposes took 301 ns instead of 286. e14 says it once more. Pages and copies cost 86 us, 56 of them idle (52 forecast) and 30 busy. Without them the loop still grew by 753.7 - 496.9 = 257 us, 90 of them idle (80 + 16 + 7 - 11 = 92 forecast) and 167 busy (140 forecast), at a clock of 0.96.

Term by term, the clock's part included where the experiment includes it:

- **Page stage and start of the stage, -290 together: -284.5.** The start took 25.2 us instead of 27.9, so it gave 3 us, not 7.
- **Waves, +214: 224.** Code fetch as the binding cost was right, and its size was a little high: 71 us of stops against 80. The waves are longer by their busy part, 153 against 134 us: records that took 16.4 ns at full clock took more where it was down. On the Trainium skill's hidden fetch ("Runtime: NRT & Kernel Launch", Instruction fetch mechanics): the wave shown above stops behind 164 records and then every 128, so here it is not hidden.
- **Ends, +5: 36 us of waits** (28.5 for `finish`, 7.5 for silus) less what came back at the weight loads; their waits for ScalarE's copies fell from 87.7 to 82.4 us, so by 5 us and not 11. I took the end of a wave's copies as met by round 15. In descending small halves PE stood some 6 us there, by the waits up to 6.7. Without pages these were at most 2.2 (e5), and without pages and copies the waits for `finish` and for silus were 13.5 us together (e14), against the 16 us of the forecast. So the rest of this term belongs to the next one.
- **Copies, +52: 86 with the pages' part** (e14). In PE's waits this was right, 56 us; the 30 us of slower work behind the waits had no term. How the 52 us were made up was also wrong in part: the copies themselves fit in better than said (22 us alone, 45 beside pages), and the "2 us of waiting in each small half" for pages were too few, for late pages cost 41 us alone. VectorE waited for them in 14 stretches, with its bias steps and `finish` behind, and PE waited for those.
- **Products, +13: more.** PE's waits for their two copies were 15.4 us where 7 were forecast, and moving the copies to ScalarE gave 16 us (e9). PE's own work on them was 9.6 us where 6 were forecast.
- **Silus, at nothing: not told from nothing.** I priced 0.37 us each and missed two table loads of 1.28 us; in the profile before the silus stood in a stage of their own, where the loads did not recur. Without these loads the loop was 10 us shorter (e4), 8 of it in PE's busy time, so it may be scatter of the clock as well.
- **Tail +31: 30. Output stage +3: 143.7 - 140.5 = 3.** Both right.

Why the clock fell is shown in part. Where PE's waits for its neighbours were cut it came back most of the way (0.94 in e5, 0.95 in e7, 0.96 in e14, from 0.90), and where the stops for code were cut but a little (0.92 in e6). The last 0.04 stay open.

The medians differ by 68 us, not 91. Which part of the 23 us between lies where can't be told from one profile each. Of the rivals, the third was nearest (3095, waves and clock): the clock did drop, as it said, but over the whole loop, while the waves took 14.0 us and not the 17.8 that it wanted. The fourth's upper end, 3024 less half of 42 us, is 3003 and not 3000.

## What to carry over

Where PE is the busy engine at full clock, a wait costs more than its length: here 145 us of new waits came with 57 us of slower work, so price them with a share for the clock, from rows of the same kernel at either level. A transfer that is hidden in its own stage isn't hidden in another engine's queue: what waits for it there holds up all that stands behind, so give such waits to an engine with nothing behind them, though it be half as fast. A large transfer should go in pieces where its queue would stand still, not in one piece ahead of small urgent ones. And when work is cut to hide one cost, see first what its neighbours in the order gave each other: here the halves of a wave ran at half the pace.

## What the runs showed of the hardware that I had not expected

- Records of 64x64 with 64 columns went at 15.6 to 16.4 ns when four quadrants took turns, and at 30 ns (256 in 7.68 us) when two did, whether these shared rows, columns or neither.
- Pieces of two quadrants that began at half clock went on in two ways. By kind (e10) one such piece, shown here, came back to full clock and took 9.23 us. By block they stayed at 0.50 for nearly all of it, as the rows in e12's part show: of 10 such pieces 8 took 13.9 us and two 13.5 and 13.7. Why was not tried.

```profile
1878.73 9.23 PE L2506 MATMUL bank<-np_flat,cm_phi 64*64 64x64 f32 x256 [1.81 <-DVE np_ob L2652]
```

- GpSimd's copies held up one kind of VectorE's instructions. Groups of VectorE in the loop, first of the changed kernel, then of e7:

```profile
L2623 DVE CUSTOM_DVE_ANT_0 np_p<-bank,np_base,np_nmax 128x512 f32<-128x512 f32 x128 | 90.9, 748 | 35.8 <-PE bank L2435 35.8
...
L2633 DVE TENSOR_TENSOR np_coef<-np_coef,gate 128x2 f32<-128x2 f32 x128 | 20.6, 161 | 4.4
```

```profile
L2643 DVE TENSOR_TENSOR np_coef<-np_coef,gate 128x2 f32<-128x2 f32 x128 | 57.0, 446 | 4.4
L2641 DVE RECIPROCAL np_coef<-np_den 128x2 f32<-128x2 f32 x128 | 20.5, 160 | 0.0
```

The product of two tensors in SBUF, 2 elements a partition, went from 161 to 446 ns in the mean. The mean hides two cases: 74 of the 128 met no copy of GpSimd and took 161 ns, and 54 overlapped one and took 836 ns in the mean, up to 1919 ns. Of the 54, 50 ended 13 to 22 ns behind the end of a GpSimd copy, so they were held until it was done; the other four took 160 ns. The reciprocal, and the 512-wide bias step, which reads PSUM (749 ns in e7), stayed as they were. What a kernel with more of such products would lose was not tried.
